# Gated delta recurrence with two heads on the partitions: its products on quarters of TensorE's array

### Which function is being tuned?

```python
G = jnp.cumsum(gc, axis=-1)
gdiff = G[..., :, None] - G[..., None, :]
decay = jnp.where(lower, jnp.exp(jnp.where(lower, gdiff, 0.0)), 0.0)
kk = jnp.einsum('bnhid,bnhjd->bnhij', kc, kc)
a_mat = jnp.where(strict, bc[..., :, None] * kk * decay, 0.0)
rhs = jnp.concatenate([vc * bc[..., None], kc * (bc * jnp.exp(G))[..., None]], axis=-1)
sol = lax.linalg.triangular_solve(a_mat, rhs, left_side=True, lower=True, unit_diagonal=True)
u, w = sol[..., :dv], sol[..., dv:]
qk = jnp.where(lower, jnp.einsum('bnhid,bnhjd->bnhij', qc, kc) * decay, 0.0)
...
v_new = u_c - jnp.einsum('bhld,bhdv->bhlv', w_c, s)
o = jnp.einsum('bhld,bhdv->bhlv', q_c, s) + jnp.einsum('bhij,bhjv->bhiv', qk_c, v_new)
s = s * ge[..., None, None] + jnp.einsum('bhld,bhlv->bhdv', k_c, v_new)
```

### What does the change do?

Heads 0 to 3 keep partitions 0 to 63, heads 4 to 7 go to partitions 64 to 127, so that tiles of 64x512 become 128x256 and the masks are stored twice, one below the other. Each small product of a head of the upper half reads partitions 64 to 127 and writes them. The products of the two halves are issued in turn. The transposes of keys, values and gates become ordinary products with the identity. The row of decays and the output, wanted on all 128 partitions, and the update of the state are computed in parts of 64 output partitions. The fill and its numbers stay.

```diff
-                nc.tensor.transpose(bX[0:64, 0:64], BG[:, cols], ident[0:64, 0:64]).then_inc(s["p_bg"], 1)
+                for i, on in enumerate(HALF):
+                    mm = nc.tensor.matmul(bX[on, 0:CH], BG[:, cols], ident[0:CH, i * HP:i * HP + CH],
+                                          start=True, stop=True)
...
-                for h in range(HEADS):
-                    mm = nc.tensor.transpose(bW(CH)[:, h, :], Kc[:, h, :], ident)
+                for p in range(HP):
+                    for i, on in enumerate(HALF):
+                        mm = nc.tensor.matmul(bW(0)[on, p, :], Kc[:, i * HP + p, :], ident, start=True, stop=True)
...
-                nc.tensor.matmul(bX[0:CH, 64:72], cst("upper", CH), bg[:, 32:40], start=True, stop=True)
-                nc.tensor.matmul(bG, ones[0:CH, :], gU[0:CH, :, :], start=True, stop=True)\
-                    .then_inc(s["p_g"], 1)
+                for on in HALF:
+                    nc.tensor.matmul(bX[on, CH:CH + HP], cst("upper")[on], bg[on, 32:32 + HP], start=True, stop=True)
+                for on in HALF:
+                    nc.tensor.matmul(right(bX)[on], ones[on, 0:CH], gU[on], start=True, stop=True)
+                for i, on in enumerate(HALF):
+                    for to in HALF:
+                        mm = nc.tensor.matmul(both[to, i, :], ones[on, 0:CH], gU[on], start=True, stop=True)
+                mm.then_inc(s["p_g"], 1)
...
-                    for h in range(HEADS):
-                        nc.tensor.matmul(hc(bG)[0:CH, h, :], Tt[0:CH, h, :], XS[0:CH, h, :],
-                                         start=True, stop=True)
-                    for h in range(HEADS):
-                        mm = nc.tensor.matmul(hc(bK)[0:CH, h, :], XS[0:CH, h, :], Tt[0:CH, h, :],
-                                              start=True, stop=True)
+                    for p in range(HP):
+                        for on in HALF:
+                            nc.tensor.matmul(left(bG)[on, p, :], Tt[on, p, :], XS[on, p, :], start=True, stop=True)
+                    for p in range(HP):
+                        for on in HALF:
+                            mm = nc.tensor.matmul(left(bK)[on, p, :], XS[on, p, :], Tt[on, p, :],
+                                                  start=True, stop=True)
...
-                for h in range(HEADS):
-                    nc.tensor.matmul(hc(bQ)[:, h, :], Sp[:, h, :], qd[:, h, :], start=True, stop=False)
-                    mm = nc.tensor.matmul(hc(bQ)[:, h, :], VN[0:CH, h, :], QKT[0:CH, h, :],
-                                          start=False, stop=True)
+                for p in range(HP):
+                    out = slice(p * CH, (p + 1) * CH)
+                    for i in range(2):
+                        for to in HALF:
+                            nc.tensor.matmul(both[to, i, out], Sp[:, i * HP + p, to], qd[:, i * HP + p, :],
+                                             start=True, stop=False)
+                    for i, on in enumerate(HALF):
+                        for to in HALF:
+                            mm = nc.tensor.matmul(both[to, i, out], VN[on, p, to], QKT[on, p, :],
+                                                  start=False, stop=True)
                 mm.then_inc(s["p_o"], 1)
-                for h in range(HEADS):
-                    mm = nc.tensor.matmul(bW(P)[:, h, :], kd[0:CH, h, :], VN[0:CH, h, :],
-                                          start=True, stop=True)
+                for p in range(HP):
+                    for i, on in enumerate(HALF):
+                        for to in HALF:
+                            mm = nc.tensor.matmul(bW(i)[to, p, :], kd[on, p, to], VN[on, p, :], start=True, stop=True)
...
-                    nc.vector.tensor_tensor(Rt[0:CH], Rt[0:CH], hc(bG)[0:CH], ALU.subtract)
-                    nc.vector.tensor_tensor(Tt[0:CH], Tt[0:CH], hc(bK)[0:CH], ALU.subtract)
+                    nc.vector.tensor_tensor(Rt, Rt, left(bG), ALU.subtract)
+                    nc.vector.tensor_tensor(Tt, Tt, left(bK), ALU.subtract)
```

More of the change, by code:

```diff
@@ L28 @@
 CH = 64
+HP = HEADS // 2
+HALF = (slice(0, CH), slice(CH, 2 * CH))
 NCH = NP_ // CH
@@ L89 @@
 _n = 0
-for _name, _w in [("ident", P), ("ones", P), ("upper", CH), ("ge", CH), ("strict", CH), ("nstrict", CH),
+for _name, _w in [("ident", P), ("ones", P), ("upper", CH), ("eye", CH), ("strict", CH), ("nstrict", CH),
                   ("levels", LEVELS * CH), ("iota", P), ("eps", 2), ("slopes", HEADS)]:
@@ L142, in program @@
         ident, ones, iota = cst("ident"), cst("ones"), cst("iota")
-        levels = cst("levels", CH).rearrange("p (l c) -> p l c", l=LEVELS)
+        levels = cst("levels").rearrange("p (l c) -> p l c", l=LEVELS)
         eps = cst("eps")[:, 0:1]
@@ L305, in program @@
         e = BIG + HEADS * NPAD
[L306 to L309, removed]
+        Kt, e = view(arena, e, HP, DH)
+        Vt, e = view(arena, e, HP, DH)
+        VN, e = view(arena, e, HP, DH)
+        kd, e = view(arena, e, HP, DH)
         assert e <= BIG + OAB_N
@@ L312, in program @@
         blk = {}
-        for name in ("gU", "Dd", "ET", "ES", "EG", "A", "Bl", "kg", "qd", "QKT", "R"):
+        for name in ("gU", "Dd", "ET", "ES", "A", "Bl", "QKT", "R", "T", "XS"):
+            blk[name], e = view(tmp, e, HP, CH)
+        for name in ("EG", "kg", "qd", "sqo", "oS", "rto"):
             blk[name], e = view(tmp, e, HEADS, CH)
[L315 to L318, removed]
+        assert e <= AT_BG - CH - 2 * HP
+        e = AT_BG - CH - 2 * HP
+        bg, e = tmp[:, e:e + CH], e + CH
+        gcol, e = tmp[:, e:e + HP], e + HP
+        ek, e = tmp[:, e:e + HP], e + HP
         assert e <= AT_BG, e
-        gU, Dd, ET, ES, EG, A, Bl, kg, qd, QKT, Rt = (blk[n] for n in (
-            "gU", "Dd", "ET", "ES", "EG", "A", "Bl", "kg", "qd", "QKT", "R"))
-        XS, oS, sqo, rto = ES, ET, gU, Dd
+        gU, Dd, ET, ES, A, Bl, QKT, Rt, Tt, XS, EG, kg, qd, sqo, oS, rto = (blk[n] for n in (
+            "gU", "Dd", "ET", "ES", "A", "Bl", "QKT", "R", "T", "XS", "EG", "kg", "qd", "sqo", "oS", "rto"))
         names = ("p_bg d_gu p_kt p_vt a_kvt p_kk p_g d_dd a_exp d_a p_x a_x p_rt d_r p_ks d_rr "
@@ L330, in program, with hc, bW, left @@
         bX, bG, bK, bQ = (psum[:, i, :] for i in range(2, 6))
[L332 to L336, removed]
+        def hc(ap):
+            return ap.rearrange("p (h c) -> p h c", c=CH)
+        def bW(n):
+            return psum[:, 6 + n, :].rearrange("p (h c) -> p h c", c=DH)
+        def left(bank):
+            return hc(bank[:, 0:HP * CH])
+        def right(bank):
+            return hc(bank[:, HP * CH:2 * HP * CH])
+        both = psum[:, 3:5, 0:HP * CH]
+        def by_half(ap):
+            return ap.rearrange("p (s h) c -> p s (h c)", s=2)
         e = 0
@@ L885, in gdn_block @@
                 wait_first(s["d_gu"], one)
-                nc.tensor.matmul(bX[0:CH, 64:72], cst("upper", CH), bg[:, 32:40], start=True, stop=True)
-                nc.tensor.matmul(bG, ones[0:CH, :], gU[0:CH, :, :], start=True, stop=True)\
-                    .then_inc(s["p_g"], 1)
+                for on in HALF:
+                    nc.tensor.matmul(bX[on, CH:CH + HP], cst("upper")[on], bg[on, 32:32 + HP], start=True, stop=True)
+                for on in HALF:
+                    nc.tensor.matmul(right(bX)[on], ones[on, 0:CH], gU[on], start=True, stop=True)
+                for i, on in enumerate(HALF):
+                    for to in HALF:
+                        mm = nc.tensor.matmul(both[to, i, :], ones[on, 0:CH], gU[on], start=True, stop=True)
+                mm.then_inc(s["p_g"], 1)
                 u = fill(u, GDN_FILL["d_a"])
                 wait_first(s["d_a"], one)
-                for h in range(HEADS):
-                    mm = nc.tensor.matmul(hc(bX)[0:CH, h, :], Bl[0:CH, h, :], ident[0:CH, 0:CH],
-                                          start=True, stop=True)
+                for p in range(HP):
+                    for on in HALF:
+                        mm = nc.tensor.matmul(left(bX)[on, p, :], Bl[on, p, :], cst("eye")[on], start=True, stop=True)
                 mm.then_inc(s["p_x"], 1)
@@ L915, in gdn_block @@
                     pe.wait_ge(state_in, 16)
-                for h in range(HEADS):
-                    mm = nc.tensor.matmul(bW(CH)[:, h, :], kg[:, h, :], Sp[:, h, :], start=True, stop=True)
+                for p in range(HP):
+                    for i, on in enumerate(HALF):
+                        mm = nc.tensor.matmul(bW(0)[on, p, :], kg[:, i * HP + p, :], Sp[:, i * HP + p, :],
+                                              start=True, stop=True)
                 mm.then_inc(s["p_ks"], 1)
@@ L920, in gdn_block @@
                 wait_first(s["d_rr"], one)
-                for h in range(HEADS):
-                    mm = nc.tensor.matmul(bW(CH)[:, h, :], Rt[0:CH, h, :], Vt[0:CH, h, :],
-                                          start=True, stop=True)
+                for p in range(HP):
```

(80 more changed lines are left out.)

16 lines of the change are left out of this document (10 added, 6 removed).

### What did one profiled run look like?

The page is one execution under the profiler, slowest core; times in us unless marked ns, Lnnn a source line. Parts: engine busy times, 40 slices in busy tenths (PEclk is TensorE's granted clock), DMA queues, the critical chain, the costliest instruction groups (busy, mean ns, idle before and its releaser), DMA issues.

```text
span 5500.0 us, 82409 instructions
## 1 busy us (share of the span) xinstructions
PE 5306.3 (96%) x35319; PEld 5108.5 (93%) x35319; DVE 3089.4 (56%) x4155; ACT 1640.1 (30%) x1765; POOL 568.5 (10%) x534
## 2 busy tenths in 40 slices
PE   7999999999888899999999999999999999999998
PEld 6999999999878899997989999999999999999997
DVE  5455434444455533322289978886553666666665
ACT  4444322222244322213222233443222222222222
POOL 0000000000000000000000023232221111111110
PEclk9999999999999999999999999999999999999999
DMA  6422322222222342222232368888776877777773
GB/s 226 156 102 102 105 61 75 70 66 72 96 89 97 120 136 92 80 95 80 89 128 101 103 235 315 312 308 299 279 278 214 303 273 261 276 264 273 274 269 139
DMA packets 257508, 950.59 MB, mean 173 GB/s; under 512 B 46464, under 2 KB 130560, under 8 KB 179456
## 3 DMA queue, kind: packets, MB, share of 16 engines
q1 hardware_dynamic: 181792, 552.11, 29.9%
q0 software_dynamic: 59360, 379.63, 18.2%
q10 hardware_dynamic: 16128, 15.60, 0.8%
HBM read 855.84 MB, written 91.43 MB: 172 GB/s over the span
## 4 chain that ended last, share of the span: by engine, by line
PE 81%; DVE 10%; issue 4%; ACT 2%; DVEq 2%; DMA 1%; ACTq 0%; POOL 0%; SPq 0%; POOLq 0%; PEldq 0%
PE psum L1131 18%; PE psum L1206 18%; PE psum L1021 11%; PE psum L854 9%; PE psum L826 7%; PE psum L1038 4%; DVE e_lo L1939 2%; PE psum L802 2%; PE psum L1170 2%; PE psum L787 1%; PE psum L906 1%; PE psum L900 1%; DVEq L2151 1%; PE psum L909 1%; DVE tmp L1838 1%
## 5 line engine op out<-in xcount | busy, mean ns | idle before, releaser
L1939 DVE TENSOR_TENSOR e_lo<-ring,e_hi 128x2048 fp32r<-128x2048 f32 x270 | 618.7, 2292 | 453.4 <-ACT e_hi L1449 438.0
L1449 ACT ACTIVATE e_hi<-ring 128x2048 fp32r<-128x2048 f32 x270 | 517.4, 1916 | 926.5 <-PE psum L1206 768.5
L1206 PE MATMUL psum<-c_hi,e_hi 128*128 128x416 f32 x2048 | 721.9, 352 | 33.7 <-DVE e_lo L1939 24.9
L1206 PE MATMUL psum<-c_hi,e_lo 128*128 128x416 f32 x2048 | 723.8, 353 | 0.0
L1131 PE MATMUL psum<-h_hi,e_hi 128*128 128x416 f32 x2032 | 718.3, 354 | 5.3 <-DVE e_lo L1939 5.3
L1131 PE MATMUL psum<-h_hi,e_lo 128*128 128x416 f32 x2048 | 722.1, 353 | 0.0
L1206 PE MATMUL psum<-c_lo,e_hi 128*128 128x416 f32 x2048 | 716.0, 350 | 0.0
L1131 PE MATMUL psum<-h_lo,e_hi 128*128 128x416 f32 x2032 | 710.3, 350 | 0.0
L854 PE MATMUL psum<-p_hi,e_lo 128*128 128x272 f32 x1792 | 526.6, 294 | 0.0
L1206 PEld LDWEIGHTS psum<-c_hi,e_hi 128*128 128x128 f32 x2048 | 385.2, 188 | 47.5 <-issue 28.4
L1131 PEld LDWEIGHTS psum<-h_hi,e_hi 128*128 128x128 f32 x2032 | 381.5, 188 | 11.0 <-DVE e_lo L1939 7.5
(11 more groups left out here) (431 smaller groups left out, 10636.6 us busy)
## 6 DMA issues: line engine op xcount, KB each, us to landing
ring<-in_weights SPq DMA_DIRECT2D x200, 1024.0 KB, 4.9
ring<-in_uT SPq DMA_DIRECT2D x128, 1024.0 KB, 5.2
ring<-in_v SPq DMA_DIRECT2D x128, 1024.0 KB, 6.9
hid<-tmp POOLq DMA_DIRECT2D x128, 208.0 KB, 6.2
gates<-arena POOLq DMA_DIRECT2D x13, 2048.0 KB, 10.1
arena<-hid SPq DMA_DIRECT2D x32, 832.0 KB, 10.0
arena<-gates SPq DMA_DIRECT2D x32, 832.0 KB, 12.8
gate_in<-tmp ACTq DMA_DIRECT2D x64, 136.0 KB, 2.8
```

What stands on the lines that cost most here:

```text
L1206: mm = nc.tensor.matmul(psum[:, d, 0:ND], w, c[p // 2][:, 2 * (p % 2) + r, :], start=(first and r == 0 and j == 0), stop=(last and r == 1 ...
L1449: nc.scalar.activation(hi_slot(n, reg), e_raw[n % R], ACT.Copy).then_inc(w_rounded, 1)
L1939: nc.vector.tensor_tensor(e_lo[n % R], e_raw[n % R], as_f32(hi_slot(n, reg)), ALU.subtract)\
```

### How long did it take before?

| what | before |
|---|---|
| median of the timed runs | 5504.94 us |
| the profiled execution | 5501.56 us |
| its span in the profile | 5500.0 us |
| TensorE busy | 5306.3 us (96%) |
| VectorE busy | 3089.4 us (56%) |
| ScalarE busy | 1640.1 us (30%) |
| share of TensorE in the chain that ended last | 81% |
| granted TensorE clock, mean | 0.98 |
| fill products (L854) in the chain | 9% |

### What happened to the run time?

New time over old: 0.9854, so faster.

| what | before | after |
|---|---|---|
| median of four timed runs | 5507.77 us | 5429.42 us |
| ratio, 95% interval | | 0.9854 (0.9833 to 0.9876) |
| span of the profiled execution | 5500.0 us | 5426.3 us |
| nine blocks: start of the first and of the last | 647.3, 1361.5 us | 648.3, 1218.1 us |
| one block, mean of eight | 89.3 us | 71.2 us |

The recurrence became shorter by more than was forecast, and 155.8 us of it were still there when the last stage began. That stage, which the change does not touch, then took 82.1 us longer. The profiled executions thus differ by 155.8 - 82.1 = 73.7 us, the medians by 78.4 us. The nine blocks end later than at the 1368 us named above: the ninth starts only at 1361.5 us, and its last product stands at 1448.2 us before and at 1285.5 us after. From the first start to there they became 800.9 - 637.2 = 163.7 us shorter.

A forecast was written before the change was run, and what follows sets the result against it. TensorE was taken to bound the recurrence's nine blocks. Overlap (11 us) and fewer shape changes (2 us) give 13 us a block, 117 us in all; about two thirds, 80 us, was taken: 5425 us, range 5350 to 5530 us.

The forecast's parts named there:

- the sum: Nine blocks of the recurrence: full overlap gives 13 us a block, 117 us; about two thirds taken, 80 us.
- TensorE is the bound, the halved work of VectorE and ScalarE does not count: Recurrence blocks: TensorE busy all 88.34 us, VectorE 39.13 us, ScalarE 22.80 us, so only TensorE's own time counts.
- Neighbours may overlap fully, but two thirds of that was taken, since weight loads need not: Small products of a block, about 22 us: full overlap saves 11 us; weight loads may overlap less well.
- The output saves 2 us by changing shape half as often: Output of each block, 5.8 us at 0.36 us a product: half as many shape changes save an estimated 2 us.
- A shorter output may save a few microseconds of clock: After each block's output the clock falls to 0.52; a shorter output may save a few microseconds more.
- Transposes as products cost 1.9 us more a block at worst: Sixteen transposes of a block become two-record products, one now 0.26 us at most; without overlap they add 1.9 us.
- The other side, no overlap at all and 5545 us: Recurrence blocks: quarters do not overlap, some 4.5 us a block added, about 5545 us; slower by over 0.3%: chance 0.17.

### Why the total was right and its parts were not

The changed kernel took 5429.4 us where 5425 us was forecast. That agreement is luck: the recurrence gained about twice what was put into the sum, and a loss that the sum did not hold, and that comes from the place of a later loop in the program, took half of it back.

**The main cause of the gain** is that the small products of two heads, on different quarters of TensorE's array, run at the same time. Eight products of 64 columns went from 1.02 us to 0.51 us, the sixteen products of the state update, on four quarters, take 0.99 us together, and a block went from 89.3 us to 71.2 us. Of these 18.1 us about 4.5 us are a clock that no longer falls, the rest overlap and fewer changes of the array's shape. With the heads of the inverse issued half by half, the same kernel needed 0.73 us for eight products and 74.9 us for a block. The nine blocks became 163.7 us shorter; 155.8 us of this were left at the start of the last stage. The first block started 1.0 us later, and 6.9 us were lost between the ninth block and the last stage; why was not looked into.

**Where half of it went**: the last stage took 1333.5 us instead of 1251.4 us, because its loop no longer stayed loaded in TensorE's instruction memory. Instruction packets there rose from 13 to 67, and TensorE waited 54.0 us for issue instead of 3.2 us; its mean clock there went from 0.99 to 0.96, as it fell in such waits, and the same products kept TensorE busy 26.7 us longer (1219.2 against 1192.5 us). A shift of the changed program by 114 empty instructions (increments of a semaphore that nothing reads) brought that stage back to 1252.0 us and the kernel to 5357.4 us; a shift of the kernel before by 142 made its stage 1347.3 us and the kernel 5600.4 us. Two more variants with the changed kernel's number of instructions had 67 packets and stages of 1323.4 and 1327.6 us, one with the number of the kernel before had 13 packets and 1252.6 us. The Trainium skill, Advanced Engine Details and Errata, ISA Cache, gives TensorE 128 KB of instructions in lines of 16 KB, 256 instructions. The packets of 16 KB agree. That lines lie on a fixed grid, so that the same loop touches more of them at one place of the program than at another, would explain the switch; only these two shifts were tried, so this part is argued and not shown.

Point by point:

- *TensorE is the bound, the halved work of VectorE and ScalarE does not count.* Right: TensorE was busy in all 71.02 us of a block, VectorE in 29.97 us (39.13 us before).
- *Neighbours may overlap fully, but two thirds of that was taken, since weight loads need not.* This is the first of two terms that were mis-sized. The overlap is full (of the 18.1 us a block some 13.6 us are left without the clock; full overlap, with 2 us for fewer changes of shape, had been put at 13 us before the cut to two thirds), and nearly fourfold where four quarters take turns (0.062 us against 0.24 us a product), which the sum did not count as a gain. The Trainium skill, TensorEngine Tiling (Array Packing), Key Properties, states that tiles load weights and multiply in parallel; the trace agrees, since two records, one of each half, start every 0.058 us.
- *The output saves 2 us by changing shape half as often.* Right in kind, too small: 5.8 us became 2.5 us, as its products also overlap.
- *A shorter output may save a few microseconds of clock.* This is the second. The mechanism was right, the size was not: the clock was 0.95 over eight blocks before and 1.00 after, about 36 us. With the output put back to one product and one, and all else dense, the clock was 0.95 over eight blocks again and a block took 80.3 us. With the output in pairs in the old layout it took 4.5 us, and the clock still fell in every block; how short it must be, and whether the products of the state take part in it there, stays open.
- *Transposes as products cost 1.9 us more a block at worst.* They cost next to nothing (9.8 us against 9.3 us over nine blocks for the keys). The price of one now was also misread: 72 records are 72 transposes, 9.3 / 72 = 0.13 us, and not 0.26 us. The eight of a block took 0.97 us before from start to start, and the sixteen records of the same eight, side by side, take 0.92 us.
- *After the recurrence the gain stays whole.* This was assumed, not said, and it is the step that failed: 82 us were lost in code that the diff does not touch, by where 1422 more instructions ahead of it (711 records of products and as many weight loads) put it.
- *The other side, no overlap at all and 5545 us.* Ruled out by the 0.51 us. A slower kernel was possible in another way: the moved loop cost 72 to 96 us in the four kernels where it was seen, about the 80 us that was forecast as the gain.

### What carries over to other kernels?

Small products that fill a quarter of the array should go to different quarters in turn, not merely to different quarters, and products of one shape should stand together: the order of issue was worth 3.7 us a block in the inverse and 9.1 us in the output, in one run each, with the clock in the second. When a change alters the number of instructions ahead of a long loop, compare that loop's instruction packets and issue waits before and after; a gain or a loss there can belong to the place of the loop. Here 114 empty instructions undid it, at a cost of 11.4 us ahead of the loop. A stage that the diff does not touch must be compared all the same, from its own start to its own end.

### What was not expected of the hardware?

- A stage of unchanged code ran 1251 to 1253 us or 1323 to 1347 us by the place of its loop in TensorE's program. In the slow place one pass loaded 9 packets of 16 KB, and TensorE stood still for 5.57 and 2.73 us in it.
- The four quarters together reach 0.062 us for a product of 64 rows, 64 columns of weights and 128 columns of data, 3.8 times the rate of one at a time.
- A product that changes the shape of the array takes 0.26 us (quarters) or 0.36 us (half and whole array), against 0.06 to 0.13 us in a run of one shape. The Trainium skill, TensorEngine Tiling (Array Packing), Key Properties, says that a change of tiling mode drains the engine; these gaps agree.
- The empty instructions were not free, though they stood where TensorE waits for its inputs: 114 moved the last stage by 11.4 us and 142 by 18.6 us. A part lies at the start: TensorE waited 18.6 and 22.9 us for issue ahead of its first products, where without the increments it waited 12.7 and 13.4 us for ScalarE. The rest came later, 3.7 and 6.1 us of it in the eight blocks, and stays open.
